# S5 Toeplitz operand and impulse responses stored position-major, and the B tables requested ahead of the spread

### Which function is being tuned?

```python
def _s5_direction(u_ctx, u_lat, lam, dt, bmat, cmat):
    lam_bar = jnp.exp(lam * dt[:, None])
    b_bar = ((lam_bar - 1.0) / lam)[..., None] * bmat
    # in chunks of the tokens, for each of 128 groups of 16 channels with 64 complex states:
    #   x[t] = lam_bar * x[t-1] + b_bar @ u[t]
    #   y[t] = Re(cmat @ x[t])
y = d_skip * u + (forward direction) + (direction over the flipped tokens)
y = gelu(y); ya, yb = split(y @ w_glu + b_glu); out = (ya * sigmoid(yb) * silu(g)) @ w_out
```

### What was edited?

`t0` and `kf` keep their sizes and get another order of axes. `t0` goes from (q, g, position, c) to (g, position, q, c), and `kf` from (q, position, c) to (position, q, c). One spread request then moves, for each of its 16 partitions, one row of 2 KB where it moved four rows of 512 B; the number of requests is the same. ScalarE's copies into `kf` write runs of 16 elements, and the matmuls of `outputs` on `t0` read their 128 columns as eight runs of 16. In SyncE's program, the request for the B table of block 2 stands ahead of the first two spreads, once `inputs(0)` is done, and in turn b of the loop the table of block b+3 is requested once `inputs(b+1)` is done, where it was the table of block b+2.

```diff
--- before.py
+++ after.py
@@ -299,13 +299,13 @@
 
         c2 = Carver()
         u5 = c2(GP5, 2, NC5)
-        t0 = [c2(BLK, 2, P) for _ in range(3)]
-
-        utok = [v.rearrange("p q g c -> p (q g c)").rearrange("p (g s c) -> p g s c", s=4, c=CH5) for v in t0[0:2]]
+        t0 = [c2(2, L5, BLK, CH5) for _ in range(3)]
+
+        utok = [v.rearrange("p g i q c -> p (g i q c)").rearrange("p (g s c) -> p g s c", s=4, c=CH5) for v in t0[0:2]]
         d_diag = c2(GP5, CH5)
         bm = [c2(2, 2, BLK, P) for _ in range(2)]
         bbd = [c2(2, 2, BLK, 2, CH5) for _ in range(2)]
-        kf = [c2(BLK, KW5) for _ in range(2)]
+        kf = [c2(2 * L5 - 1, BLK, CH5) for _ in range(2)]
         ytok = c2(L5, P)
         x5 = [[c2(2, BLK, NCL) for _ in range(2)] for _ in range(2)]
 
@@ -642,8 +642,8 @@
 
             def spread(b):
                 for s in range(L5):
-                    lo = (L5 - 1 - s) * CH5
-                    sp.dma_start(t0[b % 3][s * CH5:(s + 1) * CH5, :, 0, :], kf[b % 2][0:CH5, :, lo:lo + P])\
+                    lo = L5 - 1 - s
+                    sp.dma_start(t0[b % 3][s * CH5:(s + 1) * CH5, 0], kf[b % 2][0:CH5, lo:lo + L5])\
                         .then_inc(t0_in[b % 3], 16)
 
             sp.wait_ge(slot_done, ring_at["mla_out"] + 8)
@@ -670,13 +670,16 @@
             for b in range(2):
                 sp.wait_ge(bbd_set, b + 1)
                 load_b(b + 2)
+            sp.wait_ge(in_done, 2)
+            load_bm(2)
             for b in range(2):
                 sp.wait_ge(kf_set, BLK * (b + 1))
                 spread(b)
             for b in range(NB5):
+                if b + 3 < NB5:
+                    sp.wait_ge(in_done, 2 * (b + 2))
+                    load_bm(b + 3)
                 if b + 2 < NB5:
-                    sp.wait_ge(in_done, 2 * (b + 1))
-                    load_bm(b + 2)
                     sp.wait_ge(x5_set, 4 * (b + 1))
                     load_trig(b + 2)
                 if b + 4 < NB5:
@@ -1091,7 +1094,7 @@
                 pe.wait_ge(ytok_set, 2 * BLK * b)
                 for q in range(BLK):
                     for g in range(2):
-                        pe.matmul(psum[6 + g][q * NCL:(q + 1) * NCL, 0:P], ub[b % 2][:, q, g, NCL:NC5], t0[b % 3][:, q, g, :],
+                        pe.matmul(psum[6 + g][q * NCL:(q + 1) * NCL, 0:P], ub[b % 2][:, q, g, NCL:NC5], t0[b % 3][:, g, :, q, :],
                                   start=True, stop=False)
                 pe.wait_ge(x5_set, b * 4 + 4)
                 for d in range(2):
@@ -1502,7 +1505,8 @@
                     act.wait_ge(t0_in[(b - 2) % 3], 128 * ((b - 2) // 3 + 1))
                     act.wait_ge(t0_odd_in[(b - 2) % 3], 128 * ((b - 2) // 3 + 1))
                 for q in range(BLK):
-                    act.copy(kf[b % 2][0:2 * CH5, q, :], psum[b % 2][q * 2 * CH5:(q + 1) * 2 * CH5, 0:KW5]).then_inc(kf_set, 1)
+                    act.copy(kf[b % 2][0:2 * CH5, :, q, :],
+                             psum[b % 2][q * 2 * CH5:(q + 1) * 2 * CH5, 0:KW5].rearrange("p (i c) -> p i c", c=CH5)).then_inc(kf_set, 1)
 
             def tokens(b):
 
@@ -2371,8 +2375,8 @@
                 if b >= 3:
                     pool.wait_ge(y_done, b - 2)
                 for s in range(L5):
-                    lo = (L5 - 1 - s) * CH5
-                    pool.dma_start(t0[b % 3][s * CH5:(s + 1) * CH5, :, 1, :], kf[b % 2][CH5:2 * CH5, :, lo:lo + P])\
+                    lo = L5 - 1 - s
+                    pool.dma_start(t0[b % 3][s * CH5:(s + 1) * CH5, 1], kf[b % 2][CH5:2 * CH5, lo:lo + L5])\
                         .then_inc(t0_odd_in[b % 3], 16)
```

### What does the profiler show before the change?

The page is one execution under the profiler, slowest core; times in us unless marked ns, Lnnn a source line. Parts: engine busy times, 40 slices in busy tenths (PEclk is TensorE's granted clock), DMA queues, the critical chain, the costliest instruction groups (busy, mean ns, idle before and its releaser), DMA issues.

```text
span 1886.2 us, 27230 instructions
## 1 busy us (share of the span) xinstructions
PE 1646.9 (87%) x10616; PEld 1230.7 (65%) x10616; DVE 659.5 (35%) x1225; ACT 409.9 (22%) x922; POOL 661.3 (35%) x678
## 2 busy tenths in 40 slices
PE   3899659999999959999566699999989998999997
PEld 3444225555554438888455588888878786888786
DVE  4565936565550042230666600001023012233301
ACT  1303333323220020001544410000021001244300
POOL 0026999999899999600333200000000000000000
PEclk9999879999999989999877799999999999999999
DMA  8669878788788866326898854444423432344431
GB/s 268 192 200 250 219 167 173 173 184 205 195 193 194 192 139 148 111 67 228 253 300 280 239 160 148 154 156 133 156 77 125 134 112 67 121 148 154 150 124 61
DMA packets 241230, 318.31 MB, mean 169 GB/s; under 512 B 32274, under 2 KB 211061, under 8 KB 236405
## 3 DMA queue, kind: packets, MB, share of 16 engines
q1 hardware_dynamic: 204736, 227.58, 37.8%
q0 software_dynamic: 33072, 80.79, 20.1%
q10 hardware_dynamic: 3333, 8.71, 1.4%
HBM read 258.28 MB, written 50.33 MB: 164 GB/s over the span
## 4 chain that ended last, share of the span: by engine, by line
PE 75%; DVE 8%; DMA 5%; ACT 4%; issue 4%; SPq 3%; DVEq 0%; ACTq 0%; PEldq 0%
PE bank L830 34%; PE bank L1143 12%; PE bank L1028 6%; DMA arena<-s_b_powers 3%; PE bank L897 2%; SPq L646 2%; DMA s_turns<-arena 2%; PE bank L854 2%; PE bank L1083 1%; PE bank L1199 1%; PE bank L961 1%; PE bank L930 1%; PE bank L929 1%; PE bank L927 1%; PE bank L928 1%
## 5 line engine op out<-in xcount | busy, mean ns | idle before, releaser
L830 PE MATMUL bank<-ht,ring 128*128 128x256 f32 (+1 forms) x1664 | 425.9, 419 | 27.0 <-ACT gate L1344 16.4
L830 PEld LDWEIGHTS bank<-ht,ring 128*128 128x128 f32 x1664 | 321.9, 194 | 128.8 <-issue 89.3
L1143 PE MATMUL bank<-arena,ring 128*128 128x256 f32 x1024 | 223.2, 381 | 1.0 <-PEq L1134 1.0
L1143 PEld LDWEIGHTS bank<-arena,ring 128*128 128x128 f32 x1024 | 195.9, 191 | 28.1 <-issue 1.2
L830 PE MATMUL bank<-gate,ring 128*128 128x256 f32 (+1 forms) x640 | 195.0, 467 | 4.9 <-DVE gate L2176 3.4
L830 PEld LDWEIGHTS bank<-gate,ring 128*128 128x128 f32 x640 | 122.6, 192 | 76.8 <-issue 63.1
L1028 PE MATMUL bank<-ring,ht 128*128 128x256 f32 x512 | 116.5, 391 | 17.4 <-DVE ht L1777 17.4
L1028 PEld LDWEIGHTS bank<-ring,ht 128*128 128x128 f32 x512 | 100.5, 197 | 32.1 <-issue 17.8
L830 PE MATMUL bank<-arena,ring 128*128 128x256 f32 x480 | 108.0, 388 | 3.9 <-DVE arena L2238 3.9
L830 PEld LDWEIGHTS bank<-arena,ring 128*128 128x128 f32 x480 | 93.8, 196 | 17.9 <-DVE arena L2238 4.3
L2375 POOL DMA_DIRECT2D arena<-arena x128 | 64.7, 513 | 109.9 <-ACT arena L1505 108.0
(11 more groups left out here) (362 smaller groups left out, 2349.4 us busy)
## 6 DMA issues: line engine op xcount, KB each, us to landing
ring<-in_s_w_glu SPq DMA_DIRECT2D x32, 1024.0 KB, 5.3
ring<-in_w_mod SPq DMA_DIRECT2D x24, 1024.0 KB, 9.1
ring<-in_w_up SPq DMA_DIRECT2D x22, 1024.0 KB, 5.1
arena<-s_b_rows POOLq DMA_DIRECT2D x32, 512.0 KB, 11.6
arena<-s_power_rows POOLq DMA_DIRECT2D x32, 512.0 KB, 11.6
s_b_powers<-arena POOLq DMA_DIRECT2D x32, 512.0 KB, 3.1
s_c_powers<-arena POOLq DMA_DIRECT2D x32, 512.0 KB, 5.6
ring<-in_s_w_in SPq DMA_DIRECT2D x16, 1024.0 KB, 5.5
```

The costliest lines, as they stand in the source:

```text
L830: mm = pe.matmul(psum[2 * (u % 2) + m][:, 0:mv.free_size()], ring[:, sl, k, m * P:(m + 1) * P], mv, start=(kg == 0 and k == 0), stop=(kg = ...
L1143: mm = pe.matmul(psum[4 * par + 2 * (s // 2) + m][:, 0:S], ring[:, sl, k, m * P:(m + 1) * P], yt[:, kg * 8 + k, :], start=(kg == 0 and k = ...
```

### How long did it take before?

| what | value |
|---|---|
| time, median of 3 runs (lowest to highest) | 1883.57 us (1883.27 to 1885.47) |
| time of the profiled execution | 1888.0 us |
| span of the profiled execution | 1886.2 us |
| TensorE matmuls, busy | 1646.9 us, 87% of the span |
| VectorE, ScalarE, GpSimd, busy | 659.5, 409.9 and 661.3 us |
| mean granted clock of TensorE | 0.942 |
| chain that ended last, by engine | PE 75%, DVE 8%, DMA 5%, ACT 4%, issue 4%, SyncE's queue 3% |
| share of line 646 (SyncE's spread) in that chain | 2% |
| share of the B table loads in that chain | 3% |

### Did it help?

New time over old: 0.9958, so close to no change.

The changed kernel takes 1877.77 us (median of 7 runs, 1874.41 to 1878.73), against 1883.57 us for the kernel before in the same comparison. The ratio is 0.9958 with a 95% interval of 0.9938 to 0.9977: faster by 0.4%, about 8 us by the ratio and 5.8 us between the two medians, where 1860 us, 23.6 us less, was forecast. The profiled execution took 1877.95 us, with a span of 1876.1 us and a mean granted clock of 0.947.

What follows compares the result with a forecast made beforehand. The prediction took the S5 loop's ring through the B table as the bound: 1.5 us for each of 15 blocks, 22 us, and some 2 us from the first B table give 1860 us, between 1848 and 1874.

Steps and rivals of the forecast that it cites:

- The ring that set the pace: S5 loop: spread requests, B table, `inputs`, `outputs`, ScalarE's copies, 21.9 us for two blocks; early B request cuts some 12 us.
- The next ring, through the C table: S5 loop: C requested behind the spread; 5.3, about 2, 9.8 and about 3 us make 20 us for two blocks.
- 9.4 us a block: S5 loop: block time taken after the change, below the C ring's 10 us, saving 1.5 us for each of 15 blocks.
- The time a block before, 10.9 us: S5 loop before the change: some 10.9 us a block, with the ring at 21.9 us for two blocks.
- 18 us of DMA time from the longer rows: Spread in the S5 loop: both halves reaching 20.6 GB/s per engine with 2 KB rows saves 18 us, 1.1 us a block.
- a DMA floor of 8.5 us: S5 loop: DMA busy 9.6 us a block before; with 1.1 us a block gone, the floor is near 8.5 us.
- 2 us from the first B table: Start of the S5 loop: some 2 us saved, as the first B table no longer stands behind sixteen spread requests.
- Strided copies and matmul reads cost next to nothing: ScalarE's `kf` copies and matmul reads of `t0` in the new layout: should cost next to nothing.
- The case for slower: S5 loop: earlier 1 MB loads delay C table and spread in full queues; 1 us a block gives 1899 us; chance 0.05.

### Why the forecast of 1860 us missed

The forecast was that requesting the B tables a block earlier removes the ring that sets the pace of the S5 loop, that longer spread rows free 1.1 us of DMA time a block, and that a block then takes 9.4 us instead of 10.9, 22 us over the loop. The measured change is 0.4% (ratio 0.9958, interval 0.9938 to 0.9977), and the time a block did not change: 11.28 us before, 11.27 us after.

**Main cause.** The ring through the B table was replaced by a ring through the C table of the same length (a ring is a chain of waits that comes back to its own start, here two blocks later). In SyncE's program the C request stands behind the same eight spread requests, and in the queue its 1 MB comes behind 1 MB of B and 0.5 MB of the rotation table. It stood so before the change too: B and C were requested at 936.19 and 937.79 us in the trace before, 1.6 us apart, and at 938.51 and 940.09 us in the trace after, again 1.6 us apart. TensorE's wait for B (33.0 us over the loop) went, the wait for C went from 7.3 to 31.9 us, and the new ring measures 22.6 us for two blocks. With the C requests moved to ScalarE that wait disappeared too, but the loop lost only 2.6 us more (183.6 to 181.0 us), since the rotation table then landed after 10.3 us instead of 6.9 and VectorE waited 41.2 us for it instead of 13.8: the DMA engines were busy 0.91 of that loop. What shows this second limit, the bytes, is a kernel that leaves out the 14 B tables of blocks 2 to 15: without them the loop is 11.0 us shorter where SyncE requests C (172.6 us), and 18.9 us shorter where ScalarE does (162.1 us).

Point by point:

- *The ring that set the pace: right.* It ran through the spread requests, the B table, `inputs`, `outputs` and the copies, and the early request did cut it. With the early requests alone, TensorE's waits show C and no longer B.
- *The next ring, through the C table, at 20 us for two blocks, "with lighter queues less": this step failed.* Its terms were named in the right order but too small. The forecast had 5.3 us of spread, 2 us of other requests, 9.8 us of landing and 3 us of `responses` and copies. The trace after has 5.8, 1.6, 11.4 and 3.9 us. They add up to a ring of 22.6 us, as long as the one that it replaced, and not 20. The 9.8 us were the landing in the kernel before, and it grew to 10.7 to 11.3 us where the forecast let it shrink; why it grew is not shown. The ring of 20 us, 10 us a block, then became 9.4 us a block without a row that said so.
- *The time a block before, 10.9 us: too low.* It came from the shortest of the rings. From `outputs` of block 1 to that of block 14 the trace gives 11.28 us. The three rings after the one that was read take 22.9, 22.7 and 24.2 us for two blocks.
- *18 us of DMA time from the longer rows, and a DMA floor of 8.5 us: mis-sized.* The starting value was too low: the forecast's 9.6 us of DMA a block is 0.90 of its window of 170 us, divided by 16 blocks, but 170 us hold only 15 blocks of 11.28 us, and 0.90 x 11.28 is 10.2 us. The saving was too high: with the layout alone the two queues took 7.2 us less of DMA time in 200 us (79.1% where it was 82.7%), and the loop stayed at 186.1 us against 186.2. The forecast read GpSimd's 12 GB/s an engine as the price of short rows. The packet records show that GpSimd's half was already moved in packets of 2 KB before, and that half of its "packets" are 4-byte ones, the mean of which made 1 KB. And it priced rows of 2 KB at the 20.6 GB/s of SyncE's whole queue, most of whose bytes come in packets of 8 KB:

```
records of DMA packets that start between 904 and 1044 us of the span:
kernel   queue     bytes   packets   mean us
before   SyncE       512      6656     0.043
before   GpSimd     2048      1664     0.153
before   SyncE      8192      2943     0.366
after    SyncE      2048      1568     0.124
after    GpSimd     2048      1536     0.133
after    SyncE      8192      3200     0.371
```

  Four rows of 512 B cost 0.172 us and one of 2 KB costs 0.124, so SyncE's half fell from 512 x 0.043 / 16 = 1.38 to 128 x 0.124 / 16 = 0.99 us a block, and GpSimd's from 1.22 to 1.06. Together that is 0.55 us a block and not 1.1. The tables of 8 KB rows cost 256 x 0.371 / 16 = 5.9 us a block, and no part of the change touches them. DMA work after the change is 0.86 x 11.27 = 9.7 us a block, more than the 9.4 us forecast for the whole block. That product is an estimate of the least time and no strict bound, since the share counts packets of several queues that can overlap; in one window ahead of the loop of the kernel before it reads 1.07 (the last three columns are granted clock, DMA share and GB/s):

```profile
150.00:200.00 50.00, 49.94 (x118) 22.04 (x116) 31.19 (x21) 15.77 (x24) 37.95 (x34) 1.00 1.07 261
```

  But while all tables moved, a block took 10.60 us at the least, at a share of 0.93: that was with C requested by ScalarE and B requested behind the rotation table.
- *2 us from the first B table: right.* From the first `inputs` to `outputs(1)` it is 25.8 us before and 23.0 after, and 22.9 with the early requests alone. This is all that the loop gained.
- *Strided copies and matmul reads cost next to nothing: right.* Four `kf` copies take 1.47 us before and 1.48 after, and the sixteen matmuls on the Toeplitz operand 0.66 us in the quickest blocks of either kernel.
- *The case for slower, that B's early megabyte delays C: half right.* C did land later, and the wait did appear, but it only replaced the old one.

**What stays open.** The loop accounts for 2.6 us of the 8 us measured. In the two traces the rest lies ahead of the loop, in code that is the same. The stretch ahead of the loop takes 898.7 us in the trace before, 889.2 us after, and 886.5 to 897.5 us in the profiled executions of the six other kernels, which leave that code alone as well; the kernel before itself ran from 1874.98 to 1891.98 us in later comparisons. With the layout alone the ratio was 0.9999 and with the early requests alone 0.9992, so neither half shows 0.4%. Whether the part beyond 2.6 us belongs to the change at all is not settled.

On the two requesters, the Trainium skill's page "Trainium Kernel Development and Optimization", section "Key Constraints", says that DMAs issued by SyncE, ScalarE and GpSimd share the same 16 DMA engines and interleave, so that issuing from several only saves issue time. The trace agrees as to the shared engines: with C moved to ScalarE's queue, B and the rotation table landed after 7.8 and 10.3 us instead of 6.1 and 6.9. On the second half the trace differs, since more than issue time was saved: from request to landing C took 5.7 to 8.8 us instead of 10.7 to 11.3, now that it no longer stood behind the other tables in SyncE's queue.

On the rows, the Trainium skill's page "DMA: Bandwidth & Descriptors", section "Specifications", gives 512 B as the least transfer for line rate, and its section "Why small descriptors are slow (HBM only)" says that transfers from SBUF to SBUF don't suffer the penalty of small descriptors. The trace differs: in this loop, from SBUF to SBUF on SyncE's queue, 512 B took 0.043 us on the mean before, 11.9 GB/s an engine, and 2 KB 0.124 us after, 16.5 GB/s. These are times with the engines busy 0.90 and 0.86 of the loop, but the shortest records differ too: 25 ns and 81 ns, 20 and 25 GB/s.

### To carry to other kernels

When a request is moved out of the ring that sets the pace, write down the next ring with the landing time that its request will have in the new order, and test whether it stands behind the same requests; a ring of 20 us for two blocks leaves little to win from one of 22 us. Before giving a block time from shorter waits, multiply the DMA share by the block time, with the block time taken from start to start over many blocks: a forecast below that product needs a reason, such as fewer or cheaper bytes. When several large transfers share nearly busy engines, giving one of them a better place makes another late, so look at all landing times and not at that of the one that was moved.

### What did the runs show of the hardware?

A queue's mean packet size can mislead: GpSimd's requests with four rows of 512 B were recorded as packets of 2 KB, with as many 4-byte packets between them, so longer rows had little left to bring there (0.153 to 0.133 us each). In the same loop rows of 2 KB from SBUF to SBUF moved 16.5 GB/s an engine on SyncE's queue, while rows of 8 KB from HBM moved 22 GB/s (8192 B in 0.371 us). With the 16 engines busy 0.86 to 0.93 of the loop, the median landing of 1 MB was 5.5 to 11.3 us after its request: 5.5 to 6.6 us for B where it was the first table requested behind a spread on SyncE's queue, with C on the same queue, and 9.4 to 11.3 us for C behind the other tables.
